# Block finish moved to VectorE, rotary scores reordered, norm sums moved into the convolution's first tile

## What was changed

Three moves. The finish of every block goes from GpSimd to VectorE, in the place where the block's "s" units are evicted. In a step's scores the order plain 0, plain 1, rotary 0, rotary 1 becomes plain 0, rotary 0, rotary 1, plain 1, with the second tile's banks taken behind rotary 0. The input's own norm sums go from behind the opening's ninth tile to behind the first group of the convolution's first tile, and the inversion of RB goes behind the weights of the convolution's first two tiles.

```diff
     def finished(self, kc, g):
         gb = (kc - 16) // 2 * self.NG + g
-        return (self.V if gb == self.NGB - 1 else self.P).of("fin", gb)
+        return self.V.of("fin", gb)
...
 def pe_opening(C, pe, take):
-            if p == NP - 1 and j == 8:
-                hi, lo = C.sq0[0][:, 0, :], C.sq0[0][:, 1, :]
-                pe.wait_ge(*V.of("lo"))
...
+def pe_norms(C, pe, take):
+    hi, lo = C.sq0[0][:, 0, :], C.sq0[0][:, 1, :]
+    pe.wait_ge(*V.of("lo"))
...
+        pe_mm(pe, C.cut(b_, g), C.ones16[:, :], hi[:, a:b], True, False)
+        pe_mm(pe, C.cut(b_, g), C.ones16[:, :], lo[:, a:b], False, True).then_inc(*T(("nrm", g)))
...
 def pe_project(C, pe, take, i, halo):
+        if i == 12 and g == 0:
+            pe_norms(C, pe, take)
...
 def pe_scores(C, pe, take, x):
+    take(0, (A, ("exp", x, 0)))
+    take(1, (A, ("exp", x, 0)))
+    plain(0)
     pe.wait_ge(*P.of("r", p, g))
+    rotary(0).then_inc(*T(("qk", x, 0)))
+    if len(ti) > 1:
+        take(2, (A, ("exp", x, 1)))
+        take(3, (A, ("exp", x, 1)))
+        rotary(1)
+        plain(1).then_inc(*T(("qk", x, 1)))
...
 def dve_opening(C, dve):
-            if j > 8:
-                q_ = C.n // 3
-                if j == 9:
-                    dve.wait_ge(*A.of("rb", NG))
-                invert(32 + q_ * (j - 9), 32 + q_ * (j - 8) if j < 11 else C.n2)
...
+    squares("rest")
     dve_weights(C, dve, 50)
     dve_weights(C, dve, 51)
+    dve.e.tensor_copy(out=hi, in_=C.acc[:, :]).then_inc(*V("hi"))
...
+    dve_tt(dve, lo, C.acc[:, :], hi, ALU.subtract).then_inc(*V("lo"))
     dve_tile(C, dve, 13)
+    dve.wait_ge(*A.of("rb", NG))
+    q_ = C.n // 3
+    for k in range(3):
+        invert(32 + q_ * k, 32 + q_ * (k + 1) if k < 2 else C.n2)
+    invert(30, 32)
...
 def dve_evict(C, dve, u):
+    if u[0] == "s" and u[2]:
+        dve_finish(C, dve, u[1])
...
+def dve_finish(C, dve, gb):
+    dve.wait_ge(*A.of("inv", gb))
+    dve_tt(dve, C.rl[:, :, 0:b - a], C.rl[:, :, 0:b - a], gate, ALU.mult).then_inc(*V(("rg", gb)))
+    dve.wait_ge(*V.of("rg", gb))
+    if gb == C.NGB - 1:
+        dve.wait_ge(*T.of("pv", C.NS - 1))
+        o = C.psum[:, 4:6, 0:b - a]
+    else:
+        dve.wait_ge(*A.of("oc", gb))
+        o = C.OC[gb % C.NOC][:, :, 0:b - a]
+    dve_tt(dve, gate, o, C.rl[:, :, 0:b - a], ALU.mult).then_inc(*V(("fin", gb)))
...
 def pool_program(C, pool):
-    def finish(gb):
-        pool.e.tensor_tensor(out=C.rl[:, :, 0:b - a], in0=C.rl[:, :, 0:b - a], in1=gate, op=ALU.mult).then_inc(*C.P(("rg", gb)))
...
-        pool.e.tensor_tensor(out=gate, in0=C.OC[gb % C.NOC][:, :, 0:b - a], in1=C.rl[:, :, 0:b - a], op=ALU.mult).then_inc(*C.P(("fin", gb)))
```

More of the change, by code:

```diff
@@ L255, in place_tiles @@
         m = (2 * NF - self.J) * self.NG
-        self.nrm_bank = ((NP - 1) * m + (9 - self.J) * self.NG) % 8
-        self.conv_bank = (NP * m + self.NG + 1) % 8
+        self.conv_bank = NP * m % 8
+        self.nrm_bank = (NP * m + 1) % 8
         M0 = Z_P + max(8 * n * NF, 38 * KB + 16 * n)
@@ L670, in pe_opening @@
                 C.nb += 1
-            if p == NP - 1 and j == 8:
-                hi, lo = C.sq0[0][:, 0, :], C.sq0[0][:, 1, :]
-                pe.wait_ge(*V.of("lo"))
[L674 to L686, removed]
+def pe_norms(C, pe, take):
+    T, V, A, NG = C.T, C.V, C.A, C.NG
+    hi, lo = C.sq0[0][:, 0, :], C.sq0[0][:, 1, :]
+    pe.wait_ge(*V.of("lo"))
+    for g in range(NG):
+        b_ = C.nb % 8
+        C.nb += 1
+        a, b = C.GRP[g]
+        take(b_, (A, ("rb", g)))
+        pe_mm(pe, C.cut(b_, g), C.ones16[:, :], hi[:, a:b], True, False)
+        pe_mm(pe, C.cut(b_, g), C.ones16[:, :], lo[:, a:b], False, True).then_inc(*T(("nrm", g)))
+    hb = C.nb % 8
+    C.nb += 1
+    take(hb, (A, ("rb", NG)))
+    for c in range(8):
+        m = pe_mm(pe, C.psum[:, hb, 0:2], C.ones16[:, :], C.hsq[:, 2 * c:2 * c + 2], c == 0, c == 7)
+    m.then_inc(*T(("nrm", NG)))
 def pe_project(C, pe, take, i, halo):
@@ L861, in pe_scores, with plain @@
         pe.wait_ge(*V.of("q", p, g, h))
-    for i, (j, off, m1) in enumerate(ti):
+    r_ = C.QR[p % 2]
+    def plain(i):
+        j, off, m1 = ti[i]
         k_ = C.chunk(p, j // 4)
@@ L865, in pe_scores, with rotary @@
         for h in range(2):
-            take(2 * i + h, (A, ("exp", x, i)))
             pe.wait_ge(*A.of("k", p, j // 4, h))
-            pe_mm(pe, C.psum[:, 2 * i + h, off:b - a], k_[:, h, k0:k0 + 128], C.QN[p % 2][:, h, a + off:b], True, False)
-    pe.wait_ge(*P.of("r", p, g))
[L870 to L874, removed]
+            m = pe_mm(pe, C.psum[:, 2 * i + h, off:b - a], k_[:, h, k0:k0 + 128], C.QN[p % 2][:, h, a + off:b], i == 0, i == 1)
+        return m
+    def rotary(i):
+        j, off, m1 = ti[i]
+        k_ = C.K2[:, j * 128:j * 128 + 128]
+        pe_half(C, pe, C.psum[:, 2 * i, off:b - a], k_, r_[:, a + off:b], 0, i == 1)
+        return pe_half(C, pe, C.psum[:, 2 * i + 1, off:b - a], k_, r_[:, a + off:b], 64, i == 1)
+    take(0, (A, ("exp", x, 0)))
+    take(1, (A, ("exp", x, 0)))
+    plain(0)
+    pe.wait_ge(*P.of("r", p, g))
+    rotary(0).then_inc(*T(("qk", x, 0)))
[4 more added lines that the diff above has]
+        plain(1).then_inc(*T(("qk", x, 1)))
 def pe_values(C, pe, take, x):
@@ L1049, in act_opening @@
                                  func=AF.Square, scale=1.0).then_inc(*A("hsq"))
[L1050 to L1058, removed]
+    act.wait_ge(*T.of("nrm", C.NG - 1))
+    for g in range(C.NG):
+        c0, c1 = C.cols(g)
+        act.e.activation(out=C.RB[:, c0:c1], in_=C.cut(C.nrm_bank + g & 7, g), func=AF.Sqrt,
+                         scale=1.0 / D, bias=C.EPSA).then_inc(*A(("rb", g)))
+    act.wait_ge(*T.of("nrm", C.NG))
+    act.e.activation(out=C.RB[:, 30:32], in_=C.psum[:, C.nrm_bank + C.NG & 7, 0:2], func=AF.Sqrt,
+                     scale=1.0 / D, bias=C.EPSA).then_inc(*A(("rb", C.NG)))
 def act_conv(C, act):
@@ L1146, in act_evict @@
         if p > 0 and u[2] == 0:
-            act.wait_ge(*P.of("fin", p - 1))
+            act.wait_ge(*V.of("fin", p - 1))
         act.e.activation(out=C.rl[:, u[2], 0:w], in_=C.psum[:, b_, 0:w], func=AF.Ln, scale=1.0).then_inc(*A(("ln", p, u[2])))
@@ L1195, in act_attention @@
             if gb >= C.NOC:
-                act.wait_ge(*P.of("fin", gb - C.NOC))
+                act.wait_ge(*V.of("fin", gb - C.NOC))
             act.e.activation(out=C.OC[gb % C.NOC][:, :, 0:w], in_=C.psum[:, 4:6, 0:w], func=AF.Copy, scale=1.0).then_inc(*A(("oc", gb)))
@@ L1324, in dve_opening @@
             if j == 7:
-                squares("rest")
                 dve.wait_ge(*C.hraw_in.of("all"))
                 dve.e.tensor_copy(out=C.XG[:, :, 30:32], in_=C.hraw[:, :, :]).then_inc(*V("halo"))
[L1328 to L1337, removed]
-            if j > 8:
-                q_ = C.n // 3
-                if j == 9:
-                    dve.wait_ge(*A.of("rb", NG))
-                invert(32 + q_ * (j - 9), 32 + q_ * (j - 8) if j < 11 else C.n2)
             if j == 9:
-                invert(30, 32)
                 dve.wait_ge(*C.const_in[0].of("all"))
@@ L1349, in dve_opening @@
                 dve_weights(C, dve, 49)
+    squares("rest")
     dve_weights(C, dve, 50)
     dve_weights(C, dve, 51)
-    dve_tile(C, dve, 13)
+    hi, lo = s0_[:, 0, :], s0_[:, 1, :]
+    dve.wait_ge(*V.now())
+    dve.e.tensor_copy(out=hi, in_=C.acc[:, :]).then_inc(*V("hi"))
+    dve.wait_ge(*A.of("hsq"))
+    for m in (32, 16):
+        dve_tt(dve, C.hsq[:, 0:m], C.hsq[:, 0:m], C.hsq[:, m:2 * m], ALU.add).then_inc(*V("hsq"))
+        dve.wait_ge(*V.now())
+    dve_tt(dve, lo, C.acc[:, :], hi, ALU.subtract).then_inc(*V("lo"))
+    dve_tile(C, dve, 13)
+    dve.wait_ge(*A.of("rb", NG))
[3 more added lines that the diff above has]
+    invert(30, 32)
 def dve_conv(C, dve):
@@ L1364, in products @@
             yield g, C.psum[:, nb % 8, 0:c1 - c0], c0, c1
-            nb += 1
+            nb += NG + 2 if i == 12 and g == 0 else 1
     dve.wait_ge(*V.of("inv2"))
@@ L1540, in dve_evict @@
     dve_tt(dve, C.QN[p % 2][:, h, a:b], C.cut(C.bank_of[u], g), C.RQB[:, a:b], ALU.mult).then_inc(*V(u))
+def dve_finish(C, dve, gb):
+    T, V, A = C.T, C.V, C.A
+    p, g = divmod(gb, C.NG)
+    a, b = C.GRP[g]
+    gate = C.G[:, 2 * p:2 * p + 2, a:b]
+    dve.wait_ge(*A.of("inv", gb))
[8 more added lines that the diff above has]
+    dve_tt(dve, gate, o, C.rl[:, :, 0:b - a], ALU.mult).then_inc(*V(("fin", gb)))
 def dve_sums(C, dve, x):
@@ L1587, in dve_attention @@
         dve_evict(C, dve, u)
[L1588 to L1596, removed]
+    dve_finish(C, dve, C.NGB - 1)
 def dve_out_a(C, dve):
@@ L1781, in after @@
             load_wkv(p + 2)
-    def finish(gb):
[L1786 to L1789, removed]
-        pool.e.tensor_tensor(out=C.rl[:, :, 0:b - a], in0=C.rl[:, :, 0:b - a], in1=gate, op=ALU.mult).then_inc(*C.P(("rg", gb)))
-        pool.wait_ge(*C.P.of("rg", gb))
-        pool.wait_ge(*A.of("oc", gb))
```

(3 more changed lines are left out.)

## The program it belongs to

```python
xn = rmsnorm(x, g_in)
gB, gC, h, z_conv, c_q, c_kv, k_rope, z_attn = split(xn @ w_in)   # D_MODEL 4096
y_conv = gB * causal_short_conv(gC * h, conv_w) * silu(z_conv)     # 2048 columns, width 3
q  = rmsnorm(c_q, q_norm_g) @ w_uq      # 16 heads of 128 plain + 64 rotary
kv = rmsnorm(c_kv, kv_norm_g) @ w_ukv   # 16 heads of 128 keys + 128 values
attn = chunk_causal_attention([q_nope, rope(q_pe)], [k_nope, rope(k_rope)], v)
y = concat(y_conv, attn * silu(z_attn))
out = rmsnorm(x + y @ w_out, g_final)   # x: (2, 4096, 4096) float32
```

## The kernel as it stood

| what | us |
| --- | --- |
| median of three runs | 2549.39 (2545.43 to 2559.37) |
| profiled execution | 2547.41, span 2545.8 on core 0 |
| spans of cores 0 to 3 | 2545.8, 2535.7, 2504.8, 2509.5 |
| spans of cores 4 to 7 | 2545.6, 2544.8, 2512.9, 2524.4 |
| core 0 busy | TensorE 2423.6, VectorE 1194.0, ScalarE 545.8, GpSimd 335.7 |

### Profiler output for the unedited kernel

How to read it: one execution, slowest core, us unless ns; L and a number is a source line. 1 busy time by engine, 2 the same in 40 slices (tenths; PEclk the granted TensorE clock), 3 DMA queues, 4 the chain that set the end, 5 groups by cost and what they waited for, 6 DMA issues and landing times.

```text
span 2545.8 us, 37357 instructions; the slowest of 8 cores (2504.8 to 2545.8 us)
## 1 busy us (share of the span) xinstructions
PE 2423.6 (95%) x14187; PEld 1354.6 (53%) x14326; DVE 1194.0 (47%) x1499; ACT 545.8 (21%) x1053; POOL 335.7 (13%) x303
## 2 busy tenths in 40 slices
PE   6999999999999999999999999887888899999997
PEld 3555555555555555555555555444444566665443
DVE  4647656445544455443335333477677421115224
ACT  6872100000000000001001010455555300001013
POOL 1000000000000000000000000688788100000000
PEclk9999999999999999999999999999999999999999
DMA  8952444444444554430434444499996454448976
GB/s 176 244 149 83 138 124 145 145 152 144 151 142 146 156 156 144 131 109 24 131 108 126 133 131 105 70 127 135 135 124 141 142 154 143 143 143 251 321 245 207
DMA packets 127086, 373.76 MB, mean 147 GB/s; under 512 B 13616, under 2 KB 19376, under 8 KB 126640
## 3 DMA queue, kind: packets, MB, share of 16 engines
q1 hardware_dynamic: 106976, 311.81, 39.6%
q0 software_dynamic: 17616, 55.20, 15.6%
q10 hardware_dynamic: 2304, 4.20, 0.5%
HBM read 401.13 MB, written 58.79 MB: 181 GB/s over the span
## 4 chain that ended last, share of the span: by engine, by line
PE 85%; POOL 3%; DMA 3%; DVE 3%; issue 3%; ACT 3%; ACTq 0%; POOLq 0%; DVEq 0%; SPq 0%
PE ps L633 84%; POOL qt_a L1770 2%; DMA WQ_a<-w_uq_t 1%; DMA ust_a<-w_in_t 1%; PE ps L815 1%; POOL G_a L1793 1%; DVE HB_a L1250 0%; ACT HB_a L1231 0%; ACT rl_a L1148 0%; POOL rl_a L1790 0%; POOL qt_a L1766 0%; ACT uw_a L1021 0%; DVE RB_a L1299 0%; DVE RQB_a L1514 0%; DMA stg_a<-w_in_t 0%
## 5 line engine op out<-in xcount | busy, mean ns | idle before, releaser
L633 PE MATMUL ps<-XG,ws_a 128*128 128x360 bf16 (+2 forms) x7228 | 1271.6, 337 | 9.8 <-DVE ws_a L1250 5.4
L633 PEld LDWEIGHTS ps<-XG,ws_a 128*128 128x128 bf16 x7296 | 714.4, 98 | 562.1 <-issue 8.9
L1250 DVE TENSOR_TENSOR ws_a<-stg_a,g_in 128x1024 bf16<-128x1024 f32 x304 | 358.3, 1220 | 171.1 <-DMA stg_a<-w_in_t 171.1
L633 PE MATMUL ps<-XG,uw_a 128*128 128x360 bf16 (+1 forms) x1130 | 205.3, 341 | 25.4 <-DMA XG<-x_own 19.4
L1250 DVE TENSOR_TENSOR ACC_a<-ACC_a,PT_a 128x1024 f32<-128x1024 f32 (+7 forms) x128 | 180.8, 1412 | 18.3 <-ACT PT_a L1186 9.4
L633 PEld LDWEIGHTS ps<-XG,uw_a 128*128 128x128 bf16 x1152 | 113.5, 99 | 116.3 <-issue 31.0
L633 PE MATMUL ps<-YA_a,WO_a 128*128 128x360 bf16 x1024 | 159.3, 316 | 0.0
L633 PE MATMUL ps<-G_a,WO_a 128*128 128x360 bf16 x1024 | 158.8, 316 | 0.0
L1250 DVE TENSOR_TENSOR HA_a<-ps,XA_a 128x720 f32<-128x720 f32 x32 | 28.9, 904 | 217.0 <-PE ps L633 217.0
L633 PEld LDWEIGHTS ps<-G_a,WO_a 128*128 128x128 bf16 x1024 | 100.2, 98 | 56.0
L633 PEld LDWEIGHTS ps<-YA_a,WO_a 128*128 128x128 bf16 x1024 | 100.1, 98 | 56.1 <-issue 0.3
(11 more groups left out here) (153 smaller groups left out, 1818.6 us busy)
## 6 DMA issues: line engine op xcount, KB each, us to landing
stg_a<-w_in_t SPq DMA_DIRECT2D x304, 512.0 KB, 5.4
WO_a<-wbf SPq DMA_DIRECT2D x128, 512.0 KB, 4.5
wbf<-w_out_t POOLq DMA_DIRECT2D x64, 512.0 KB, 18.4
XA_a<-x_own SPq DMA_DIRECT2D x32, 360.0 KB, 4.5
outA<-HA_a SPq DMA_DIRECT2D x32, 360.0 KB, 13.1
ust<-w_in_t SPq DMA_DIRECT2D x21, 512.0 KB, 8.3
XG<-x_own POOLq DMA_DIRECT2D x15, 616.0 KB, 12.5
wst_a<-w_ckv SPq DMA_DIRECT2D x16, 576.0 KB, 5.4
```

Source lines behind the costliest of these rows:

```text
L633: return pe.e.matmul(o, l, r, start=start, stop=stop, skip_group_check=True)
L1250: return dve.e.tensor_tensor(out=o, in0=a, in1=b, op=op)
```

## Measured

About level: a run takes 0.32% less time than it did.

The kernel after takes 2544.15 us, the median of 20 runs, against 2552.53 us for the kernel before in the same comparison: ratio 0.9968, 95% interval 0.9953 to 0.9982, or 8.4 us less. Ratios leave disturbed runs out, so they differ a little from those of the medians. Core 4 ends last in 13 of the 17 executions that the ratio rests on and core 0 in the other 4; cores 1 and 5 never do (medians 2535.7 and 2538.1 us for cores 0 and 4, 2524.1 and 2519.4 us for cores 1 and 5).

A forecast was written before the change was run, and what follows sets the result against it. TensorE was taken to bound the kernel, busy 95% of the span. Core 0 was to gain about 4 + 8 + 3 = 15 us, core 5 about 4 + 3 = 7; the slower decides: 2549 - 7 = 2542 us, range 2531 to 2551.

The forecast's parts named there:

- the small gain of 7 us: Whole kernel: core 5 gains about 4 + 3 = 7 us and, as the slower core, sets 2549 - 7 = 2542 us.
- The opening's term of 4 us: Start of the convolution: reciprocals put behind the first two tiles' multiplies take 4 us off, alike on cores 0, 4 and 5.
- 1 us on for a new wait: Opening: norm sums now need VectorE's high and low halves behind 128 columns of weights, which may cost about 1 us.
- So up to 8 us may come back on core 0: Attention: the finish on VectorE takes 1.2 instead of 2.4 us, shortening TensorE's 30.3 us wait for the logarithm; up to 8 us.
- 3 us from the rotary order: Attention: rotary scores before the second plain pair start the first exponential earlier and keep TensorE fed; 3 us.
- the 11 us of the forecast: Attention on core 0: 8 us from the finish and 3 us from the rotary order, in its sum 4 + 8 + 3.
- The slower decides: Whole kernel: core 0 gains about 15 us, core 5 about 7 us, and the slower sets the time, 2542 us.
- core 5 with 7 us: Core 5 gains about 4 us in the opening and 3 us from the rotary order, so it decides the kernel's time.
- the zero of the forecast: Attention on core 5: the finish's small gain there is set against VectorE's stop for the inverse, as zero.
- The feared stop of VectorE: Attention: VectorE, working in order, stands until the inverse is ready, with row sums behind it; 1 us in each of 24 blocks.
- a slower outcome: Whole kernel: VectorE's stop delays row sums and exponentials, giving about 2566 us after the 7 gained; chance of slower 0.10.

## Afterwards

### Why the prediction was right, and where its sum was not

The forecast of 2542 us stands beside a measured 2544.15 us, and the small gain of 7 us beside one of 8.4. The terms of the sum are another matter: one was too small, two could not be seen where they were to arrive, and the core that decides was another. That the total came out so close is in part luck.

**The main cause is the start of the convolution.** With only the norm sums and the inversion of the root moved, the kernel took 2540.36 against 2547.26 us, ratio 0.9977 (0.9966 to 0.9989); the whole change has 0.9968 (0.9953 to 0.9982). The other two parts gave no resolved gain alone: 1.0005 (0.9991 to 1.0019) for the rotary order, 1.0004 (0.9972 to 1.0036) for the finish. The two together, without the norm sums, were not run; the ratios of the whole change and of the norm sums alone differ by 0.0009, about 2 us, which the intervals don't resolve.

**The opening's term of 4 us was mis-sized; it measured 7.3 to 7.4 us.** The prediction took the two waits for scaled weights off (5.5 us on core 5, 5.4 on core 0) and put 1 us on for a new wait. Both were right: the old waits went, and TensorE waits 1.1 to 1.5 us for the low half of the norm sums instead. What it left out is that the two waits also lowered TensorE's clock. On core 0 the 16 products behind the first wait took 4.09 us, where 32 such products take 5.07 us in the kernel after: 1.6 us lost. Behind the second, the granted clock was 0.50, the lower of its two levels (1.2 against 2.4 GHz), from 242.1 to 245.3 us: another 1.6 us lost. With the waits gone the clock is 1.00 from 234 to 245 us. So 5.4 - 1.5 + 3.2 = 7.1 us is to be expected, and attention began 7.4 us earlier with this part alone. On core 4 the waits were 6.8 us and the clock was at 0.50 for 2.5 us behind the second alone: 6.8 - 1.5 + 1.3 = 6.6 us, against 7.3 measured. The remaining 0.3 and 0.7 us are not accounted for.

**"So up to 8 us may come back on core 0" from the finish, and 3 us from the rotary order: neither could be seen there.** The mechanism was right as far as TensorE's wait for the logarithm goes. The finish is shorter on VectorE (a median of 908 against 2398 ns for the product with the block's values), and TensorE's wait for the logarithm on core 0 fell from 30.3 to 16.6 us. But its wait for the query weights rose from 6.5 to 14.9 us on core 0 and from 4.2 to 18.6 us on core 4, and attention took 396.0 and 398.8 us there, inside the 393.8 to 402.8 us that the same two cores took with the old attention code. The step that failed is the tacit one that the time a wait gives back is free. On cores 0 and 4 the DMA engines were busy for the whole of 1660 to 1910 us in the kernel before as in the kernel after (share 1.00 to 1.01). GpSimd issues 64 loads there that cast the output weights to bfloat16; with 32 of them moved into the convolution, and the others at half the pace, the share on core 0 fell to 0.49. So with all casts in attention, attention was held by loads.

That the gain went there, and was not absent, is shown by the same move made to both kernels. With it, attention on cores 0 and 4 takes 391.7 and 389.4 us with the old code and 375.4 and 375.5 us with the new: 16.3 and 13.9 us that the finish and the rotary order save once the loads leave room, somewhat more than the 11 us of the forecast. The finish on VectorE without the rotary order lies between, at 381.9 and 386.3 us. These lengths come from one profile each, and the two kernels without the whole change ran only once with the casts moved. Whether what holds attention is the DMA engines' time or the place of the query weights behind the casts in GpSimd's queue wasn't separated; moving the casts relieves both.

**"The slower decides", core 5 with 7 us: it was cores 0 and 4.** The prediction took core 5 for one of the slow cores because it ended only 1.0 us before core 0 in the one profiled execution of the kernel before. In the 17 later executions of that kernel that the experiments' ratios rest on, core 5 never ended last; its median end was 2536.4 us against 2543.9 for core 0. On cores 1 and 5 the rotary order was worth far more than the 3 us forecast: attention fell from 578.9 us to 569.8 and 571.6 us with that part alone, while ScalarE's exponential waited 40.6 instead of 86.8 us for TensorE on core 5. The finish alone gave these cores 0.8 and 1.6 us, near the zero of the forecast. The norm sums alone brought core 5's median end from 2536.4 to 2527.8 us and left core 1's where it was (2534.4 and 2534.8). So cores 1 and 5 gained from the rotary order, cores 0, 4 and 5 from the norm sums, and in the kernel after 0 and 4 ended last in all 17 executions. With the norm sums alone core 1 ended last in 3 of 7; there the rotary order helps the whole kernel a little, by taking core 1 out of the way. The sum came out right by coincidence: cores 0 and 4 showed none of their forecast 11 us in attention and gained 7.3 to 7.4 us at the start of the convolution, close to the 7 us that core 5 was to have.

**The feared stop of VectorE is real, and what it cost did not show in the time.** The prediction saw a slower outcome in which VectorE's stop for the inverse holds up the row sums, and with them the exponentials two steps on, by 1 us in each of 24 blocks. VectorE stood 44.3 us for the inverse over 24 blocks on core 0, about 1.8 us each. The exponentials' waits for row sums went both ways: from 9.7 to 3.6 us on core 0, from 1.2 to 13.2 on core 4 (9.6 of it in one wait), from 5.6 to 17.9 on core 5. With the finish alone moved, attention on cores 1 and 5 still took 0.8 and 1.6 us less than before. One thing worked against the stop: the additions of the row sums became faster at the same time, on core 0 from 1412 to 1070 ns in the mean. That comes with the finish: with the finish alone on VectorE they took 1064 ns, with the rotary order alone 1469. The Trainium skill's GPSIMD Engine Reference, section Specifications, says that GpSimd and VectorE share their way to SBUF and contend when VectorE reads two inputs from it, as these additions do; the trace agrees, with 1412 ns beside GpSimd's finish and 1064 ns without it.

### What to carry to other kernels

A wait that falls on the core that ends last is a gain only if nothing else holds that stretch; read the DMA share of the stretch first, since at a share of 1.01 two parts worth 14 to 16 us moved the time by nothing that could be resolved. Where TensorE waits a few microseconds twice in a row, price the clock behind the waits as well as the waits (here 3.2 us beside 5.4 on core 0, 1.3 beside 6.8 on core 4). And name the core that decides from more than one execution, and anew after each term: parts that help different cores don't add up.

### What the runs showed of the hardware

- Two waits of 2.36 and 2.99 us at the start of the convolution on core 0, with 4.1 us of products between them, left a mean granted clock of 0.60 to 0.79 in the three stretches from 234 to 245 us. On core 4 a wait of 2.36 us left it at 1.00, and one of 4.46 us was followed by 2.5 us at 0.50. With one wait of 1.1 to 1.5 us there it stayed at 1.00 on both cores. These are single profiles.
- The loads that cast the output weights cost the DMA engines far more than their bytes suggest: a share of 1.01 at 131 GB/s in attention, where the convolution's loads need 0.48 for 148 GB/s (core 0 before, 420 to 600 us). With half of the casts gone the share fell by 0.52 and the traffic by 48 GB/s only, and the query weights landed in 5.3 us (median) instead of 13.7.
- Loads of different engines hinder each other. Casts issued by GpSimd in the convolution raised TensorE's waits for scaled weights, which SyncE loads, from 13.0 to 52.0 us on core 3. The Trainium skill's DMA: Bandwidth & Descriptors, section Issuing engines are not separate DMA queues, has it that loads of all engines run on the same 16 DMA engines and interleave; the trace agrees by these two numbers.
- The busy time of an engine is no fixed price: VectorE took over 46 instructions and was not busier (core 0 1189.4 against 1194.0 us, core 4 1188.4 against 1188.6), as its additions of the row sums fell by 43 to 44 us on these cores with GpSimd's finish gone.
